# Moving the first weight tile's low part from VectorE to GpSimd, and two operand high parts from ScalarE to VectorE

**Profile.** How to read it: one execution, slowest core, us unless ns; L and a number is a source line. 1 busy time by engine, 2 the same in 40 slices (tenths; PEclk the granted TensorE clock), 3 DMA queues, 4 the chain that set the end, 5 groups by cost and what they waited for, 6 DMA issues and landing times.

```text
span 1172.3 us, 25199 instructions
## 1 busy us (share of the span) xinstructions
PE 1156.0 (99%) x10614; PEld 1079.6 (92%) x10614; DVE 543.7 (46%) x974; ACT 625.3 (53%) x1002; POOL 895.5 (76%) x689
## 2 busy tenths in 40 slices
PE   9999999999999999999999999999999999999998
PEld 9998999999998999998999999899889988999997
DVE  5543566633652221115552333767876455423334
ACT  6666765458534545455644444789342327444444
POOL 6988668876986999997899999589600025999994
PEclk9999999999999999999999999999999999999999
DMA  7655345645566666564565656655300034555563
GB/s 284 199 163 179 127 136 165 204 154 163 190 215 206 189 185 192 183 190 156 192 183 189 186 184 193 208 162 178 112 3 4 6 108 150 191 183 188 188 184 104
DMA packets 53631, 192.69 MB, mean 164 GB/s; under 512 B 6288, under 2 KB 7184, under 8 KB 53136
## 3 DMA queue, kind: packets, MB, share of 16 engines
q1 hardware_dynamic: 51792, 184.36, 49.7%
q10 hardware_dynamic: 1728, 6.73, 1.6%
HBM read 188.97 MB, written 1.05 MB: 162 GB/s over the span
## 4 chain that ended last, share of the span: by engine, by line
PE 93%; DVE 4%; ACT 2%; issue 1%; DMA 0%; POOL 0%; ACTq 0%; DVEq 0%
PE product L536 18%; PE product L537 18%; PE product L538 18%; PE bank L648 7%; PE bank L650 7%; PE bank L649 7%; PE bank L1165 3%; PE product L1165 3%; PE product L737 1%; PE bank L695 1%; PE product L739 1%; PE product L738 1%; PE product L1112 1%; PE bank L536 1%; PE product L1090 1%
## 5 line engine op out<-in xcount | busy, mean ns | idle before, releaser
L512 POOL TENSOR_TENSOR weight_lo<-raw_ring,weight_hi 128x512 fp32r<-128x512 f32 x684 | 890.7, 1333 | 259.3 <-ACT weight_hi L2395 241.6
L2395 ACT ACTIVATE weight_hi<-raw_ring 128x1024 fp32r<-128x1024 f32 x338 | 357.1, 1060 | 388.3 <-DMA raw_ring<-in_ffn_gu 106.5
L536 PE MATMUL product<-operand_B_hi,weight_hi 128*128 128x256 f32 x1104 | 311.4, 282 | 0.1
L537 PE MATMUL product<-operand_B_lo,weight_hi 128*128 128x256 f32 x1104 | 311.1, 282 | 0.0
L538 PE MATMUL product<-operand_B_hi,weight_lo 128*128 128x256 f32 x1104 | 310.9, 282 | 0.0
L536 PEld LDWEIGHTS product<-operand_B_hi,weight_hi 128*128 128x128 f32 x1104 | 208.0, 188 | 3.1 <-POOL weight_lo L512 0.3
L537 PEld LDWEIGHTS product<-operand_B_lo,weight_hi 128*128 128x128 f32 x1104 | 207.7, 188 | 3.0
L538 PEld LDWEIGHTS product<-operand_B_hi,weight_lo 128*128 128x128 f32 x1104 | 207.9, 188 | 0.0
L536 PE MATMUL product<-operand_A_hi,weight_hi 128*128 128x256 f32 x712 | 204.6, 287 | 0.1
L538 PE MATMUL product<-operand_A_hi,weight_lo 128*128 128x256 f32 x712 | 200.9, 282 | 0.0
L537 PE MATMUL product<-operand_A_lo,weight_hi 128*128 128x256 f32 x712 | 200.7, 282 | 0.0
(11 more groups left out here) (400 smaller groups left out, 1511.1 us busy)
## 6 DMA issues: line engine op xcount, KB each, us to landing
raw_ring<-in_w_in SPq DMA_DIRECT2D x95, 512.0 KB, 3.6
raw_ring<-in_ffn_gu SPq DMA_DIRECT2D x88, 512.0 KB, 4.2
raw_ring<-in_ffn_down SPq DMA_DIRECT2D x44, 512.0 KB, 4.2
raw_ring<-in_w_mlp_up SPq DMA_DIRECT2D x32, 512.0 KB, 4.3
raw_ring<-in_w_mlp_down SPq DMA_DIRECT2D x32, 512.0 KB, 4.3
raw_ring<-in_w_out SPq DMA_DIRECT2D x16, 512.0 KB, 3.5
raw_ring<-in_w_gmlp_v SPq DMA_DIRECT2D x8, 512.0 KB, 3.6
raw_ring<-in_w_branch_c SPq DMA_DIRECT2D x8, 512.0 KB, 3.6
```

The lines of the kernel that those rows point to most:

```text
L512: last = k.nc.gpsimd.tensor_tensor(k.wlo[:, slot, part], k.raw[:, slot, part], k.whi[:, slot, part].bitcast(F32), ALU.subtract)
L536: mm(ps, w_hi, op.hi[:, b, :], start=b == 0, stop=False)
L537: mm(ps, w_hi, op.lo[:, b, :], start=False, stop=False)
L2395: k.nc.scalar.activation(k.whi[:, slot, 0:w], k.raw[:, slot, 0:w], ACT.Copy).then_inc(k.s["hi_ready"], 1)
```

**Starting point.**

| what | value |
|---|---|
| median of 3 runs | 1177.7 us (1174.08, 1177.92, 1177.7) |
| the profiled execution's own time | 1174.08 us |
| its span in the profile | 1172.3 us |
| TensorE busy (PE) | 1156.0 us, 99% of the span |
| GpSimd busy (POOL) | 895.5 us, 76% |
| ScalarE busy (ACT) | 625.3 us, 53% |
| VectorE busy (DVE) | 543.7 us, 46% |
| chain of work that ended last | PE 93%, DVE 4%, ACT 2%, issue 1% |
| mean granted clock of TensorE | 0.997 of full speed |

**Reference program.**

```python
h = x                                                  # [1, 256, 1024]
hn = rms_norm(h, norm_mix_g[l])                        # x * gain / rms(x)
proj = jnp.einsum('bsd,de->bse', hn, w_in[l])
za, zb, zc, xbc, dt_raw, g_raw = jnp.split(proj, SPLIT_POINTS, axis=-1)
...                                                    # three mixers, an MLP, then a second block
```

**Change tried.** The two halves of the first tile's low part are computed by GpSimd in place of VectorE, ahead of its loop over the other tiles; GpSimd no longer waits for all of the operand's low parts before it begins that loop. The high parts of operand blocks 6 and 7 are computed by VectorE in place of ScalarE, before the low parts of blocks 4 and 5. A later counter on `op_hi` starts at 6 where it started at 8.

```diff
+HIGHS = 6
...
     before_rwkv = k.segs["out_2"].start
-    pool.wait_ge(k.s["op_ready"], KB)
+    for half in range(2):
+        pool.wait_ge(k.s["hi_ready" if half else "first_hi"], 1)
+        part = slice(512 * half, 512 * half + 512)
+        k.nc.gpsimd.tensor_tensor(k.wlo[:, 0, part], k.raw[:, 0, part], k.whi[:, 0, part].bitcast(F32),
+                                  ALU.subtract).then_inc(k.s["lo_ready" if half else "half_lo"], 1)
     low_parts(1, before_rwkv)
...
     for b in range(4):
         v.wait_ge(s["op_hi"], b + 1)
         stream_low(b)
-    for half, (high, low) in enumerate((("first_hi", "half_lo"), ("hi_ready", "lo_ready"))):
-        v.wait_ge(s[high], 1)
-        part = slice(512 * half, 512 * half + 512)
-        nv.tensor_tensor(k.wlo[:, 0, part], k.raw[:, 0, part], k.whi[:, 0, part].bitcast(F32),
-                         ALU.subtract).then_inc(s[low], 1)
     v.wait_ge(s["x_half"], 16)
-    for b in range(4, KB):
+    for b in range(HIGHS, KB):
+        st.do(nv.tensor_scalar(op.hi[:, b, :], k.x[:, b, :], col(k, "norm_mix_g", b), None, ALU.mult))
+    for b in range(4, HIGHS):
         v.wait_ge(s["op_hi"], b + 1)
+        stream_low(b)
+    st.settle()
+    for b in range(HIGHS, KB):
         stream_low(b)
...
-    high_parts = [KB]
+    high_parts = [HIGHS]
...
     act.wait_ge(s["x_half"], 16)
-    for b in range(4, KB):
+    for b in range(4, HIGHS):
         stream_high(b)
```

**Outcome.** Run time went up by 0.51%.

The changed kernel takes 1182.62 us (median of 8 runs, 1179.8 to 1185.22) where the kernel before, timed with it, takes 1177.37 us. The ratio is 1.0051 with a 95% interval of 1.0038 to 1.0063, so the change costs 4.5 to 7.4 us. The profiled execution took 1183.84 us, its span is 1181.9 us and its mean granted clock 0.994 (0.997 before). That pair of profiles is 9.8 us apart, more than the medians: the profiled execution of before, at 1174.08 us, was one of its fastest.

What follows compares the result with a forecast made beforehand. TensorE, busy for 99% of the span, was taken to bound the kernel. The terms summed to between -0.5 and +0.15 us, taken as -0.3 us, giving 1177.4 us, range 1174.0 to 1179.2 us.

Steps and rivals of the forecast that it cites:

- What bounds the kernel, and where the change acts: TensorE, busy for 99% of the span; only its waits in the first 14 us can move the end.
- these waits are short: TensorE's waits in the first 14 us, such as 0.16 us of tile 1's low products for GpSimd, are short.
- GpSimd's part: Tile 0's low halves, about 1.26 us each from 7.8 us, ready at 9.1 and 10.4 us; tile 1's near 12.95 us.
- The price of VectorE's instructions beside GpSimd: Two added VectorE multiplications: 0.42 us each, operand complete at 10.3 us, or 0.75 us each, ready near 11.0 us.
- The sum: TensorE's start: 0.35 us gained or 0.3 us lost at the operand, 0.16 us regained; between -0.5 and +0.15 us.
- the sign of trouble: A tensor-scalar with a column factor took 1.51 us for 512 columns beside GpSimd; half, 0.75 us, estimated per multiplication.
- The way to a slower kernel: From 7.8 to 10.4 us each multiplication waits out one 1.26 us subtraction: 1 to 2 us late, 1179.5 us; slower 0.07.

**Why the prediction was wrong, and where.**

The forecast was 1177.4 us, with a range up to 1179.2 us; the kernel took 1182.62 us. The cause of the loss, outright: with GpSimd subtracting from 7.93 us on, without a gap, each of VectorE's six instructions behind that point waited until the running GpSimd instruction (1.29 to 1.47 us each) had ended. The two multiplications that make the high parts of blocks 6 and 7 took 2.60 us, and the low parts of blocks 4 to 7 took 5.75 us. With the weight halves left on VectorE, so that GpSimd was idle beside them, they took 0.61 and 1.66 us, and the kernel 0.9997 of the time before; with both moved but GpSimd's subtractions cut into pieces half as long, 1.52 and 3.58 us, and the kernel 1.0012 of it. The operand was complete at 16.3 us instead of 10.6 us. TensorE, which needs it, waited, and during the waits its granted clock fell to the lower level (0.50 from 16 to about 22 us).

- **What bounds the kernel, and where the change acts: right, but for the size.** The forecast looked to TensorE's waits at the start alone, and it is there that the traces differ: 7.9 of the 9.6 us between the two spans are there when the norm's products begin (25.41 against 17.48 us). That these waits are short was wrong: they came to 4.7 us. Where the other 1.7 us arise was not traced.
- **GpSimd's part: right for the two halves.** Forecast were the first half at 9.1 us and the second at 10.4 us; the two took from 7.93 to 10.51 us. Tile 1's low part, forecast at 12.95 us, was done at 13.20 us, since GpSimd's subtractions became longer too, beside VectorE's low parts.
- **The price of VectorE's instructions beside GpSimd: wrong, and the step that decided.** The sum took 0.42 to 0.75 us for a multiplication and kept 0.42 us for a low part, its price with GpSimd idle. They measured 1.30 and 1.44 us. The sum even had the sign of trouble, a multiplication of 512 columns in 1.51 us far later in the kernel, but scaled it by its columns. It is a wait for the other engine and does not scale that way: at 256 columns it was 1.30 us. That form was also taken for the only one with a column factor, which it is not. Two tensor-scalar forms of the kernel before, the first also a multiplication of 256 columns by a column, with GpSimd idle, the second of 4 columns with GpSimd at a subtraction (durations ns min/median/max):

```profile
L2304 DVE TENSOR_SCALAR arena<-arena,cols x4: 348/348/354, 851.3 to 852.1; 128x256 f32<-128x256 f32 x4
```
```profile
L1950 DVE TENSOR_SCALAR small<-cols x1: 1264/1264/1264, 749.2 to 749.2; 128x4 f32<-128x4 f32 x1
```

  The price beside GpSimd has little to do with the columns.
- **The low parts were taken as untouched.** The rows of before could have told. Two VectorE forms of the same size, elsewhere in that kernel (durations ns min/median/max):

```profile
L1832 DVE TENSOR_TENSOR operand_B_lo<-arena,operand_B_hi x76: 414/1007/1618, 374.2 to 1159.7; 128x256 fp32r<-128x256 f32 x76
```
```profile
L1925 DVE TENSOR_TENSOR pre<-product,rs x84: 408/414/425, 565.5 to 1158.3; 128x256 f32<-128x256 f32 x84
```

  The first reads two tensors from SBUF and takes 0.41 to 1.62 us; the second reads one of its two from PSUM and never takes more than 0.43 us, though GpSimd was running at nearly all starts of either. The operand's low part reads two from SBUF. Two instances of the first form, each with the subtraction it met, show where the spread comes from:

```profile
570.82 1.57 DVE L1832 TENSOR_TENSOR operand_B_lo<-arena,operand_B_hi 128x256 fp32r<-128x256 f32 x1 [0.79 <-ACT operand_B_hi L2712]
```
```profile
570.81 1.29 POOL L512 TENSOR_TENSOR weight_lo<-raw_ring,weight_hi 128x512 fp32r<-128x512 f32 x1
```
```profile
411.03 0.41 DVE L1832 TENSOR_TENSOR operand_B_lo<-arena,operand_B_hi 128x256 fp32r<-128x256 f32 x1
```
```profile
409.85 1.30 POOL L512 TENSOR_TENSOR weight_lo<-raw_ring,weight_hi 128x512 fp32r<-128x512 f32 x1
```

  One started just behind the start of a subtraction, the other just ahead of the end of one. Of the 75 instances that met a running subtraction, 74 ended 0.28 to 0.36 us after it, and one waited out the next as well (1.62 us).
- **The way to a slower kernel was named but cut short.** The forecast let, as a rival, each multiplication wait for one subtraction, with the operand and the first low half 1 to 2 us late, 1179.5 us. The wait was right for the multiplications; it holds for the four low parts too, and the operand was then 5.7 us late. The first low half was not late: TensorE's products with it began at 9.29 us in both kernels. The range, up to 1179.2 us, ended below even this rival.
- **The clock was left out.** With TensorE's waits filled by other matmuls the granted clock stayed at 1.00, and from the last waiting product to the norm's products it took 6.5 us, not 9.0 us: 2.5 us of the 7.9 us are the lower clock. The late start of that product is 5.7 us of them. In the kernel before the same way took 6.8 us, with a wait for GpSimd in it; that gives the 0.3 us by which the two parts exceed the whole.
- **The two halves of the change do not add up.** Moving the weight halves alone gave 1.0011 of the time before (0.9997 to 1.0026), moving the high parts alone 0.9997 (0.998 to 1.0015), both 1.0051 (1.0038 to 1.0063). Alone, the first left a gap in GpSimd's work, as tile 1's high part came later from ScalarE (10.94 us instead of 10.47 us), and one low part went through it in about 0.5 us; with both, ScalarE was quicker, GpSimd ran without a gap, and two more instructions of VectorE stood in its stretch.

What the Trainium skill says bears on this. Its page "SBUF — State Buffer", section "Who interferes with whom", says that a VectorE instruction with two SBUF inputs contends with a GpSimd instruction that reads SBUF, that a tensor-scalar can as well in a mode that uses both ports, that a reduction does not, that the shared ports are an exclusive lock, and that in such a mode whoever issues first has them for the whole instruction. The traces agree: 1.44 us against 0.42 us for the two-input form, 1.30 against 0.31 us for the multiplication (in which mode it ran, no run here shows); the reductions of the norm, all beside a running GpSimd, take 2.0 to 2.1 us in every trace, with subtractions of 512 columns and of 256. The measured loss for GpSimd is small beside it: a subtraction of 512 columns took 1.43 us in the mean between 10.5 and 17 us, against 1.30 us at the start of the kernel before, where VectorE was idle or at a reduction.

What stays open: in the traces the norm's products are 7.9 us later, in the timed runs the kernel is 4.5 to 7.4 us slower. Single executions spread by 5.4 us (8 runs of the changed kernel) and 7.5 us (31 runs of the one before), with the granted clock (the fastest of before have 0.999 or more, the slowest 0.994), and the trace shows one of them; whether every execution loses the clock for as long as the profiled one did is not shown, nor is it shown in time what filling the waits brings (1.0041, 1.0026 to 1.0056, against 1.0051, 1.0038 to 1.0063).

**What to carry to other kernels.**

Before moving work between VectorE and GpSimd, price each VectorE instruction that will overlap GpSimd from rows where GpSimd runs beside it, and look at the spread of one form (0.41 to 1.62 us here), not at its mean or its price alone: here it was the rest of the running GpSimd instruction and 0.28 us more. Work that TensorE waits for should not stand on VectorE in two-input SBUF form, or as a tensor-scalar like the one here, while GpSimd runs long instructions; shorter GpSimd instructions (0.8 us instead of 1.3 us) cut the wait in about the same ratio. And in a kernel bound by TensorE, a wait can cost twice, for itself and for the products at the lower clock behind it: here the clock fell during waits of 4.7 us and cost 2.5 us more, while during waits of 1.5 us, with the weight halves moved alone, it stayed at 1.00.

**What the runs showed of the hardware that was not expected.**

VectorE and GpSimd took turns instruction by instruction, and a low part ended 0.28 to 0.29 us after the subtraction that it met: beside subtractions of 512 columns a 128x256 low part took 1.44 us, beside ones of 256 columns 0.90 us, and 0.42 us alone. An instruction that happened to start in a 0.35 us gap of GpSimd went through at its own speed (0.47 us). A tensor-scalar of 4 columns took 1.26 us beside a subtraction. TensorE's clock fell to half between 15 and 16 us, after it had been mostly idle from 10 us on, and was back at 22 us; with the same waits filled with matmuls it stayed at 1.00.
